# Three moves in the order of ScalarE and VectorE inside a fused attention and linear-mixer loop

## The chip, the cores and the metric

The kernel runs on one core of one Trainium2 chip. The metric is device time in microseconds for one whole execution. Everything is computed in float32.

## The reference, cut to what matters

The reference runs two blocks one after the other. The first has two layers with a mixer each (mLSTM, then retention) and an expert-choice feed-forward. The second block, "hybrid", mixes 512 tokens of width 1024 in three ways side by side, and then has an ordinary gated feed-forward. The change lies in the hybrid mixers:

```python
# attention, 4 heads, two score maps each, blocks of 128 queries
p = softmax(q k^T * scale + bias, causal)
w = p[:, :, 0] - lam * p[:, :, 1]
a_out = w @ v
# gated linear mixer, 4 heads, 8 chunks of 64 tokens
b = cumsum(log_a);  q_dec = q * exp(b);  k_inv = k * exp(-b)
k_end = k * exp(b_last - b);  decay = exp(b_last)
o = (q_dec k_inv^T * causal) v + q_dec @ state
state = state * decay + k_end^T v
# and a multi-scale pooling of 256 channels with a product behind it
```

## The kernel before

`hybrid_mixers` is one block in which each engine has a program of its own, ordered by hand; the engines meet at semaphores only, and each engine's instructions run in order. The attention is cut into 16 units u (4 heads by 4 blocks of 128 queries; block i has (i+1) x 128 keys; the last head's blocks run in reverse order). A unit passes through these stages:

- TensorE `scores(u)` (L2628): two score products into PSUM.
- VectorE (L3031): scale and bias into `s`, two instructions; later `tensor_reduce` (L3037), the row maximum. Between them stands the reciprocal of the unit before (L3035), which waits for that unit's exponentials.
- ScalarE `exponentials(u)` (L2847): two exponentials with row sums.
- ScalarE `make_diag(u)` (L2839): waits for the reciprocal of unit u and makes two diagonal matrices.
- TensorE `turn(u)` (L2638): products of the exponentials with the diagonals, which turn, normalise and subtract at once. It waits for both diagonals, and until the turned copy of unit u-1 is out of the same PSUM bank.
- ScalarE `keep_turned(u)` (L2855): the copy out of that bank.
- TensorE `mix(u)` (L2650): the product with the values.

TensorE's loop is staggered: iteration u runs `scores(u+1)`, one piece of other work, `turn(u-1)`, a second piece, `mix(u-2)`. The other pieces are the products of values (`values`, L2605) in iterations 0 to 3, then those of the linear mixer: `turn_k` (L2657, it turns the decayed keys `k_end`), four `linear_scores` (L2667), eight `outer` (L2677), then the pool products (L2685) and two `linear_mix` (L2694, L2698), and at the end the sums for the norms. The values are evicted from PSUM by ScalarE in `keep_v` (L2829), two in each of the units 0 to 3.

VectorE does its part of the linear mixer behind unit u's maximum: `decays()` in unit 1, `decayed()` (L2970 to L2973) in unit 3, four `mask` (L2977) in units 4 to 6, eight `grow` (L2983, L2986) in units 6 to 10, each waiting for its product on TensorE. `decayed()` multiplies the four-fold exponentials of ScalarE (L2921 to L2924, signal `linear_exp`) with queries and keys; `turn_k` waits for its last product and for all twelve evictions of values. `state(0)`, the zero state of the linear mixer, lies in the room of the layer's input `K.h`, so its memset waits until ten products of values have been evicted. `grow(0)` in unit 6 is the first to read it.

In ScalarE's loop (L2910 to L2941) step u is: the diagonals of unit u-1, the exponentials of unit u, the turned copy of unit u-1, two evictions of values (u below 4), and then what belongs to this step: the exponentials of the decays at u = 3, the copy of the turned keys (L2927) at 4, the copy and square of a finished head (L2860, L2862) at 5, 9 and 13, the pool's and the linear mixer's copies at 10 to 12, and the logarithm and root of the first norms at 14. After the loop come the diagonals and the turned copy of the last unit.

After the block, the stage "hout" multiplies the mixed output with its weights and takes over all engines.

Of the kernel before, what the change touches and what calls it, by code (L numbers as in the profile page):

```python
# [33 lines left out]
LT, CT = LAT // P, CTX // P  # L34
# [2507 lines left out]
def hybrid_mixers(nc, K, dram, feed, f, v, mixed, T, sig):  # L2542
# [10 lines left out]
    NUM = len(units)  # L2553
    with ExitStack() as ctx:
# [15 lines left out]
        state = lambda n: K.h[:, 4 + n // 2, (n % 2) * W:(n % 2 + 1) * W]  # L2570
# [8 lines left out]
        with nc.Block() as block:  # L2579
# [245 lines left out]
            def _(act):  # L2825
                def keep_v(t):
                    c, tt = divmod(t, LT)
                    act.wait_ge(sig["hv"], t + 1)
                    act.activation(v[:, tt, c * CHUNK_COLS:(c + 1) * CHUNK_COLS], ps[:, t % 2, 0:CHUNK_COLS],  # L2829
                                   ACT.Copy).then_inc(sig["v"], 1)  # L2830

                def keep_bias(h):
                    act.wait_ge(sig["reversed"], h + 1)
                    act.activation(bias[:, h], ps[:, 4 + h % 2], ACT.Copy).then_inc(sig["bias"], 1)

                def make_diag(u):
                    act.wait_ge(sig["inverse"], u + 1)
                    for m in range(2):
                        act.activation(diag[:, u % 2, m], (K.ident, minus)[m][:], ACT.Copy,  # L2839
                                       scale=inverse[:, u % 2, m:m + 1]).then_inc(sig["diag"], 1)  # L2840

                def exponentials(u):
                    h, i = units[u]
                    act.wait_ge(sig["top"], u + 1)
                    for m in range(2):
                        sv = s[:, u % 3, m, 0:(i + 1) * P]
                        act.activation(sv, sv, ACT.Exp, bias=top[:, u % 2, m:m + 1],  # L2847
                                       accum_out=total[:, u % 2, m:m + 1]).then_inc(sig["exp"], 1)

                def keep_turned(u):  # L2850
                    h, i = units[u]
                    act.wait_ge(sig["turned"], u + 1)
                    if u >= 2:
                        act.wait_ge(sig["mixed"], u - 1)
                    act.activation(wt[:, u % 2, 0:i + 1].rearrange("p j c -> p (j c)"), ps[:, 6, 0:(i + 1) * P],  # L2855
                                   ACT.Copy).then_inc(sig["turned_out"], 1)

                def keep_head(h):
                    act.wait_ge(sig["mixed"], LT * (h + 1))
                    act.activation(mixed[:, h], ps[:, 7], ACT.Copy).then_inc(sig["out"], 1)  # L2860
                    act.wait_ge(sig["out"], h + 1)
                    act.activation(head_sq(h), halves(mixed[:, h]), ACT.Square).then_inc(sig["head_squared"], 1)  # L2862
# [13 lines left out]
                def keep_pool(t):  # L2876
                    act.wait_ge(sig["pool_product"], t + 1)
                    act.activation(mixed[:, 6 + t], ps[:, (t + 1) % 2], ACT.Copy,
                                   scale=K.col("pool_scale", t)).then_inc(sig["pool_out"], 1)
# [27 lines left out]
                keep_bias(2)  # L2907
                keep_bias(3)

                for u in range(NUM):  # L2910
                    if u >= 1:
                        make_diag(u - 1)
                    exponentials(u)
                    if u >= 1:
                        keep_turned(u - 1)
                    if u < 4:
                        keep_v(4 + 2 * u)
                        keep_v(5 + 2 * u)
                    if u == 3:
                        act.wait_ge(sig["decays"], 1)  # L2920
                        act.activation(q_dec[:], b[:], ACT.Exp)  # L2921
                        act.activation(k_inv[:], b[:], ACT.Exp, scale=-1.0)
                        act.activation(k_end[:], to_end[:], ACT.Exp)
                        act.activation(decay[:], by_chunk(b)[:, :, C - 1], ACT.Exp).then_inc(sig["linear_exp"], 1)  # L2924
                    if u == 4:
                        act.wait_ge(sig["k_turned"], 1)
                        act.activation(z[:], ps[:, 0], ACT.Copy).then_inc(sig["k_tok"], 1)  # L2927
                    if u % LT == 1 and u > LT:
                        keep_head(u // LT - 1)
                    if u == 10:  # L2930
                        keep_pool(0)
                    if u == 11:
                        keep_pool(1)
                        keep_linear(0)
                    if u == 12:
                        keep_linear(1)
                    if u == 14:
                        act.wait_ge(sig["first_summed"], 1)
                        act.activation(root[0:96], ps[0:96, 1], ACT.Ln, bias=K.col("eps")[0:96]).then_inc(sig["first_log"], 1)
                        act.wait_ge(sig["first_log"], 1)  # L2940
                        act.activation(root[0:96], root[0:96], ACT.Exp, scale=-0.5).then_inc(sig["first_root"], 1)  # L2941
                make_diag(NUM - 1)
                keep_turned(NUM - 1)
                keep_last(0)
                keep_last(1)
# [9 lines left out]
            def _(dve):  # L2955
                step = Steps(dve, sig["dve"])
# [18 lines left out]
                def mask(h):  # L2975
                    dve.wait_ge(sig["linear_scores"], h + 1)
                    dve.tensor_tensor(att[:, h].rearrange("p (t c) -> p t c", c=P),  # L2977
                                      ps[:, (h + 1) % 2].rearrange("p (t c) -> p t c", c=P),
                                      T["causal"][:].unsqueeze(1).to_broadcast([P, LT, P]), ALU.mult).then_inc(sig["masked"], 1)
# [45 lines left out]
                for u, (h, i) in enumerate(units):  # L3025
                    if u >= 3:
                        dve.wait_ge(sig["turned"], u - 2)
                    n0, n = (3 - i) * P, (i + 1) * P
                    for m in range(2):
                        dve.wait_ge(sig["scores"], 2 * u + m + 1)  # L3030
                        dve.scalar_tensor_tensor(s[:, u % 3, m, 0:n], ps[:, 2 + 2 * (u % 2) + m, 0:n], rq[:, i * H + h, m:m + 1],  # L3031
                                                 bias[:, h, n0:n0 + n], ALU.mult, ALU.add).then_inc(sig["biased"], 1)
                    if u >= 1:
                        dve.wait_ge(sig["exp"], 2 * u)
                        dve.reciprocal(inverse[:, (u - 1) % 2], total[:, (u - 1) % 2]).then_inc(sig["inverse"], 1)  # L3035
                    dve.wait_ge(sig["biased"], 2 * u + 2)
                    dve.tensor_reduce(top[:, u % 2], s[:, u % 3, :, 0:n], AX_X, ALU.max, negate=True).then_inc(sig["top"], 1)  # L3037
                    if u == 0:
                        log_sigmoid()
                    elif u == 1:  # L3040
                        decays()
                    elif u == 3:
                        dve.wait_ge(sig["v"], 3 * LT - 2)
                        step(dve.memset(state(0), 0.0))
                        decayed()
                    elif u == 4:
                        mask(0)
                    elif u == 5:
                        mask(1)
                        mask(2)  # L3050
                    elif u == 6:
                        mask(3)
                        grow(0)
                    elif 7 <= u < 10:
                        grow(2 * (u - 7) + 1)
                        grow(2 * (u - 6))
                    elif u == 10:
                        grow(7)
                        dve.sem_inc(sig["states"], 1)
                    elif u == 13:  # L3060
                        dve.wait_ge(sig["linear_squared"], 2)
                        dve.wait_ge(sig["silu"], 1)
                        for m in range(2):
                            dve.scalar_tensor_tensor(mixed[:, 4 + m], mixed[:, 4 + m], K.col("gla_norm_g"), f[:, 10 + m],
                                                     ALU.mult, ALU.mult).then_inc(sig["linear_gated"], 1)
# [280 lines left out]
```

## Time and profile before

| | |
|---|---|
| time, median of 3 runs | 2787.76 us (2786.32 to 2788.07) |
| the profiled execution's own time | 2796.32 us |
| its span in the trace | 2794.5 us |
| mean granted TensorE clock | 0.966 |
| PE (TensorE) busy | 2557.3 us, 92% |
| PEld (weight load) busy | 1822.2 us, 65% |
| DVE (VectorE) busy | 1113.7 us, 40% |
| ACT (ScalarE) busy | 419.1 us, 15% |
| POOL (GpSimd) busy | 241.2 us, 9% |

PE, DVE, ACT and POOL name the engines in the views. Times in a timeline are microseconds from the span's start. A bracket at the end of a row tells how long the engine stood idle before it and what released it. The granted clock is a share of TensorE's full 2.4 GHz; its other level is 0.50, which is 1.2 GHz. The hybrid mixers take the stretch from about 2165 to 2318 us, and their loop over the units begins at about 2192.

### The profile page before, as it was taken

What the parts mean: (1) busy time and instruction counts of PE and PEld (TensorE: products, weight loads), DVE (VectorE), ACT (ScalarE), POOL (GpSimd) and SP (SyncE); (2) the same over time, 40 slices, a digit from 0 to 9 for tenths busy, and PEclk for the clock granted to TensorE, in tenths of its full rate; (3) what the DMA queues carried; (4) which work ended last, traced back from release to release, by engine and by line L of the source; (5) the groups of instructions that cost most, each with busy time, mean ns of one, the idle gap of its engine ahead of it and who ended that gap; (6) DMA issues with size and microseconds to landing.
All of it is one profiled execution on the core that took longest, in us unless ns stands there. A gap on an engine that the chain in (4) does not pass through costs nothing. (4 is left out here: it accounts for less than half of the span.)

```text
span 2794.5 us, 53289 instructions
## 1 busy us (share of the span) xinstructions
PE 2557.3 (92%) x23915; PEld 1822.2 (65%) x23915; DVE 1113.7 (40%) x1968; ACT 419.1 (15%) x942; POOL 241.2 (9%) x219
## 2 busy tenths in 40 slices
PE   7999989699999988999799699888879998999999
PEld 3587655488887754688436465444448767788888
DVE  4652644411111115337655423223244345534451
ACT  2112531300000002001231200000010342110000
POOL 0000001122223200001100100000010301000000
PEclk9999999799999999999899899999999979999999
DMA  7351325699999991115345699999942200322211
GB/s 305 125 175 57 118 91 225 237 385 402 402 402 400 398 387 75 61 60 145 105 144 218 238 415 417 416 417 416 417 194 78 81 1 2 120 91 88 96 73 62
DMA packets 111804, 596.57 MB, mean 213 GB/s; under 512 B 13249, under 2 KB 36737, under 8 KB 48041
## 3 DMA queue, kind: packets, MB, share of 16 engines
q1 hardware_dynamic: 96200, 560.19, 51.2%
q0 software_dynamic: 12000, 22.48, 3.2%
q10 hardware_dynamic: 3376, 10.49, 0.9%
q8 instruction: 189, 3.10, 0.5%
q14 instruction: 39, 0.31, 0.0%
HBM read 575.96 MB, written 16.10 MB: 212 GB/s over the span
## 5 line engine op out<-in xcount | busy, mean ns | idle before, releaser
L1227 PE MATMUL moe_ps<-room,moe_xs 128*32 128x256 f32 x9984 | 580.8, 382 | 61.5 <-DMA room<-in_experts 45.3
L1227 PEld LDWEIGHTS moe_ps<-room,moe_xs 128*32 128x32 f32 x9984 | 394.4, 110 | 245.3 <-DMA room<-in_experts 63.8
L1227 PE MATMUL moe_ps<-room,moe_hid_t 128*32 128x256 f32 x4720 | 270.4, 380 | 7.3 <-DMA room<-in_experts 7.1
L1227 PEld LDWEIGHTS moe_ps<-room,moe_hid_t 128*32 128x32 f32 x4720 | 182.9, 110 | 92.5 <-DMA room<-in_experts 17.3
L1469 DVE TENSOR_TENSOR moe_hid<-moe_silu,moe_ps 128x512 f32<-128x512 f32 x32 | 22.0, 688 | 367.8 <-PE moe_ps L1227 358.9
L1421 DVE SCALAR_TENSOR_TENSOR x_feat<-moe_ps,mod,x_feat 128x512 f32<-128x512 f32 (+1 forms) x160 | 104.7, 717 | 119.8 <-PE moe_ps L1295 119.6
L1374 ACT ACTIVATE moe_silu<-moe_ps 128x512 f32<-128x512 f32 x32 | 19.1, 597 | 768.5 <-PE moe_ps L1227 750.6
L1493 DVE TENSOR_SCALAR moe_y<-moe_ps,moe_gates 128x256 f32<-128x256 f32 x42 | 17.7, 478 | 256.8 <-PE moe_ps L1227 256.8
L1263 POOL DMA_INDIRECT acc<-moe_y,moe_rows_id x42 | 69.1, 1645 | 335.9 <-DVE moe_y L1493 327.3
L1912 PE MATMUL mlstm_psg<-h_feat,room 128*128 128x384 f32 x256 | 90.4, 497 | 1.3 <-ACT room L2008 1.3
L1684 PE MATMUL v_ps<-room,h_feat 128*128 128x256 f32 x384 | 85.9, 382 | 0.0
L561 PE MATMUL ffg_ps<-h_feat,feed_f_slots 128*128 128x256 f32 x352 | 81.9, 385 | 1.4 <-DVE h_feat L764 0.9
L561 PE MATMUL ffu_ps<-h_feat,feed_f_slots 128*128 128x256 f32 x352 | 80.1, 380 | 1.9 <-PEq L488 1.4
L1684 PEld LDWEIGHTS v_ps<-room,h_feat 128*128 128x128 f32 x384 | 72.0, 190 | 13.1 <-issue 3.7
L561 PEld LDWEIGHTS ffg_ps<-h_feat,feed_f_slots 128*128 128x128 f32 x352 | 67.8, 193 | 13.0 <-issue 2.5
L561 PEld LDWEIGHTS ffu_ps<-h_feat,feed_f_slots 128*128 128x128 f32 x352 | 66.7, 190 | 11.7 <-issue 1.8
L1912 PEld LDWEIGHTS mlstm_psg<-h_feat,room 128*128 128x128 f32 x256 | 46.1, 190 | 32.2 <-issue 4.3
L1295 PE MATMUL moe_ps<-moe_onehot,moe_alone_y 32*128 32x512 f32 x512 | 64.0, 613 | 2.6 <-DVE x_feat L1421 1.8
L1183 POOL DMA_INDIRECT moe_rows<-h_rows,moe_rows_id x32 | 30.7, 958 | 386.5 <-DVE moe_xs L1450 345.9
L561 PE MATMUL ffd_ps<-ff,feed_f_slots 128*128 128x256 f32 x264 | 58.6, 380 | 1.9 <-PEq L488 1.4
L561 PEld LDWEIGHTS ffd_ps<-ff,feed_f_slots 128*128 128x128 f32 x264 | 50.0, 190 | 9.4 <-issue 1.8
L2400 PE MATMUL ret_pss<-room 128*128 128x512 f32 x96 | 46.8, 633 | 6.7 <-DVE reta_prob L2492 5.3
(682 smaller groups left out, 3857.4 us busy)
## 6 DMA issues: line engine op xcount, KB each, us to landing
room<-in_experts SPq DMA_DIRECT2D x365, 1024.0 KB, 28.2
x_feat<-in_ada_w SPq DMA_DIRECT2D x16, 1024.0 KB, 5.4
moe_slot<-in_experts SPq DMA_DIRECT2D x12, 1024.0 KB, 27.6
feed_f_slots<-in_ffn_gate SPq DMA_DIRECT2D x11, 1024.0 KB, 4.9
feed_f_slots<-in_ffn_up SPq DMA_DIRECT2D x11, 1024.0 KB, 4.8
feed_f_slots<-in_ffn_down SPq DMA_DIRECT2D x8, 1408.0 KB, 6.1
room<-in_ada_w SPq DMA_DIRECT2D x10, 1024.0 KB, 5.4
qk_ada_w<-in_ada_w SPq DMA_DIRECT2D x8, 1024.0 KB, 4.9
```

The costliest lines, as they stand in the source:

```text
L561: mm = pe.matmul(bank(c, b), lhs, mov, start=(begin and k == 0), stop=(k == hk - 1), skip_group_check=True)
L1183: pool.indirect_dma_start(out=rows[:, g], out_offset=None, in_=h_rows, in_offset=bass.IndirectOffsetOnAxis(rows_id[:, g, e:e + 1], 0)).the ...
L1227: mm = pe.matmul(group_ps(part, g)[32 * q:32 * q + 32], turned[:, k * GROUP:(k + 1) * GROUP], weights[:, m, q], start=(k == 0 and g != 1), ...
L1263: pool.indirect_dma_start(out=acc, out_offset=bass.IndirectOffsetOnAxis(rows_id[:, g, e:e + 1], 0), in_=y[:, g], in_offset=None, compute_o ...
L1295: mm = pe.matmul(ps[:, place(u), 0:span(u)], result[quad, g, (dt % 2) * P:(dt % 2 + 1) * P], onehot[quad, which, g, 0:span(u)], start=(beg ...
L1374: ins = act.activation(silu[:, 0:2].rearrange("p g c -> p (g c)"), lat_ps(GATE), ACT.Silu)
L1421: return dve.scalar_tensor_tensor(xv, ps[:, where, 0:span(u)], K.mod[:, layer, r, 5 * KT + dt, :], xv, ALU.mult, ALU.add)
L1469: ins = dve.tensor_tensor(hid[:, 0:2].rearrange("p g c -> p (g c)"), silu[:, 0:2].rearrange("p g c -> p (g c)"), lat_ps(UP), ALU.mult)
L1493: ins = dve.tensor_scalar(y[:, g], group_ps(DOWN, g), gates[:, g, e, :], None, ALU.mult)
L1684: mm = pe.matmul(product(u)[:, i], K.h[:, k, (m + i) * P:(m + i + 1) * P], feed.slot(c)[:, k], start=(k == 0), stop=(k == kt - 1), skip_gr ...
L1912: mm = pe.matmul(ps_g[:, 0:TOK // 2], w[:, k], K.h[:, k, a:a + TOK // 2], start=(k == 0), stop=(k == KT - 1), skip_group_check=True)
L2400: pe.matmul(ps_s[:, u % 4], k[:, h, j * P:(j + 1) * P], q[:, h], start=True, stop=True).then_inc(sig["scores"], 1)
```

## The change

It has three parts. In ScalarE's loop the four exponentials of the decays move from step 3 to step 2. In VectorE's loop the wait for ten evictions and the memset of `state(0)` move from unit 3 to unit 5, so `decayed()` no longer stands behind them. And from unit 5 on ScalarE makes the diagonals of unit u right behind the exponentials of unit u, ahead of the turned copy of unit u-1 and of the rest of the step; in step 5 it makes those of unit 4 and of unit 5. The single `make_diag(NUM - 1)` after the loop goes, as it is now in the loop.

```diff
--- before.py
+++ after.py
@@ -2907,16 +2907,19 @@
                 keep_bias(2)
                 keep_bias(3)
 
+                SOON = 5
                 for u in range(NUM):
-                    if u >= 1:
+                    if 1 <= u <= SOON:
                         make_diag(u - 1)
                     exponentials(u)
+                    if u >= SOON:
+                        make_diag(u)
                     if u >= 1:
                         keep_turned(u - 1)
                     if u < 4:
                         keep_v(4 + 2 * u)
                         keep_v(5 + 2 * u)
-                    if u == 3:
+                    if u == 2:
                         act.wait_ge(sig["decays"], 1)
                         act.activation(q_dec[:], b[:], ACT.Exp)
                         act.activation(k_inv[:], b[:], ACT.Exp, scale=-1.0)
@@ -2939,7 +2942,6 @@
                         act.activation(root[0:96], ps[0:96, 1], ACT.Ln, bias=K.col("eps")[0:96]).then_inc(sig["first_log"], 1)
                         act.wait_ge(sig["first_log"], 1)
                         act.activation(root[0:96], root[0:96], ACT.Exp, scale=-0.5).then_inc(sig["first_root"], 1)
-                make_diag(NUM - 1)
                 keep_turned(NUM - 1)
                 keep_last(0)
                 keep_last(1)
@@ -3040,12 +3042,12 @@
                     elif u == 1:
                         decays()
                     elif u == 3:
-                        dve.wait_ge(sig["v"], 3 * LT - 2)
-                        step(dve.memset(state(0), 0.0))
                         decayed()
                     elif u == 4:
                         mask(0)
                     elif u == 5:
+                        dve.wait_ge(sig["v"], 3 * LT - 2)
+                        step(dve.memset(state(0), 0.0))
                         mask(1)
                         mask(2)
                     elif u == 6:
```

## Rows read from the trace of the kernel before

**Rows 1.** page, part 2: TensorE's granted clock in 40 slices, tenths
```profile
PEclk9999999799999999999899899999999979999999
```

**Rows 2.** windows: stretch, length; busy us and count per engine; PEclk; DMA share, GB/s
```profile
2168.00:2230.80 62.80, 59.44 (x287) 44.71 (x284) 20.38 (x34) 23.20 (x59) 23.75 (x20) 1.00 0.22 76
2230.80:2268.30 37.50, 36.12 (x130) 27.58 (x131) 14.71 (x33) 12.12 (x37) 0.00 (x0) 0.50 0.01 2
2268.30:2315.00 46.70, 41.57 (x272) 28.66 (x270) 20.89 (x42) 27.64 (x74) 0.00 (x0) 1.00 0.00 1
```

**Rows 3.** timeline of PE: start, us, engine, line, op, tiles, count [idle before <-releaser]
```profile
2221.67 1.50 PE L2638 MATMUL hym_ps<-hym_diag,hym_s 128*128 128x128 f32 x12
...
2231.01 1.11 PE L2657 MATMUL hym_ps<-ident,hym_yd 128*128 128x128 f32 x4 [3.31 <-DVE hym_yd L2973]
2232.33 3.79 PE L2638 MATMUL hym_ps<-hym_diag,hym_s 128*128 128x128 f32 x16 [0.20 <-ACT hym_diag L2839]
```

**Rows 4.** timeline of ACT, around the end of unit 3
```profile
2217.58 0.38 ACT L2829 ACTIVATE hy_v<-hym_ps 128x256 f32<-128x256 f32 x1 [2.80 <-PE hym_ps L2605]
...
2226.66 0.38 ACT L2829 ACTIVATE hy_v<-hym_ps 128x256 f32<-128x256 f32 x1 [2.69 <-PE hym_ps L2605]
2226.95 0.62 ACT L2921 ACTIVATE hym_ya<-hym_b 128x512 f32<-128x512 f32 x1
...
2228.50 0.20 ACT L2924 ACTIVATE hym_decay<-hym_b 128x8 f32<-128x8 f32 x1
```

**Rows 5.** timeline of DVE, the first decayed product
```profile
2228.81 0.69 DVE L2971 SCALAR_TENSOR_TENSOR hym_ya<-hym_ya,hy_f 128x512 f32<-128x512 f32 x1 [10.46 <-ACT hym_decay L2924]
```

**Rows 6.** timeline of PE, sixteen products of L2638 at full clock
```profile
2291.62 2.05 PE L2638 MATMUL hym_ps<-hym_diag,hym_s 128*128 128x128 f32 x16
```

**Rows 7.** timelines of DVE and PE, from grow(0) to turn(6), and iteration 11
```profile
2255.63 0.42 DVE L2983 TENSOR_TENSOR hym_low<-hym_ps,hyt_heads 128x256 f32<-128x256 f32 x1 [2.46 <-PE hym_ps L2677]
...
2256.61 1.41 DVE L3031 SCALAR_TENSOR_TENSOR hym_s<-hym_ps,hym_rq,hym_bias 128x512 f32<-128x512 f32 x2
...
2258.87 2.93 PE L2638 MATMUL hym_ps<-hym_diag,hym_s 128*128 128x128 f32 x12 [0.97 <-ACT hym_diag L2839]
...
2279.22 1.13 PE L2628 MATMUL hym_ps<-hy_f 64*128 64x512 f32 x4
```

**Rows 8.** PE's late waits; DVE's reciprocals; waits view, 2195:2325; lines view, L2855
```profile
2296.09 2.05 PE L2638 MATMUL hym_ps<-hym_diag,hym_s 128*128 128x128 f32 x16 [1.12 <-ACT hym_diag L2839]
...
2300.97 1.60 PE L2638 MATMUL hym_ps<-hym_diag,hym_s 128*128 128x128 f32 x12 [1.51 <-ACT hym_diag L2839]
...
2306.45 1.16 PE L2638 MATMUL hym_ps<-hym_diag,hym_s 128*128 128x128 f32 x8 [0.94 <-ACT hym_diag L2839]
...
2308.66 0.71 PE L2638 MATMUL hym_ps<-hym_diag,hym_s 128*128 128x128 f32 x4 [0.38 <-ACT hym_diag L2839]
...
2289.71 0.17 DVE L3035 RECIPROCAL hym_inverse<-hym_total 128x2 f32<-128x2 f32 x1 [0.60 <-ACT hym_s L2847]
...
2301.93 0.17 DVE L3035 RECIPROCAL hym_inverse<-hym_total 128x2 f32<-128x2 f32 x1 [1.76 <-ACT hym_s L2847]
...
PE hym_ps L2638 <- ACT hym_diag L2839: 6.3, 8, 1.5
...
L2855 ACT ACTIVATE hym_wt<-hym_ps 128x128 f32<-128x128 f32 (+3 forms) x16 | 7.0, 434 | 30.8 <-PE hym_ps L2638 30.8
```

**Rows 9.** PE timeline, two waits; windows around them and after the mixers
```profile
1331.69 2.85 PE L561 MATMUL rg_ps<-x_feat,rg_s 128*128 128x256 f32 x9 [2.55 <-DVE rg_s L600]
...
460.49 1.07 PE L302 MATMUL mout_ada_ps<-mout_ada_w,cond 128*32 128x256 f32 x16 [2.29 <-DMA mout_ada_w<-in_ada_w]
...
455.00:465.00 10.00, 7.71 (x37) 4.12 (x37) 6.80 (x10) 1.95 (x3) 3.61 (x2) 1.00 0.59 212
1330.00:1335.00 5.00, 3.31 (x11) 2.80 (x12) 4.96 (x5) 0.70 (x2) 5.00 (x3) 0.81 0.32 134
...
2316.00:2323.00 7.00, 3.86 (x9) 2.61 (x9) 4.93 (x8) 0.38 (x1) 0.00 (x0) 0.51 0.00 0
```

## Prediction, made before the change was run

> **What bounds the kernel now.** I started with the page: TensorE is busy 92% of the span and no other engine more than 40%, so an edit of ScalarE's and VectorE's order pays only where TensorE stands idle for them, or runs at its lower clock because of that. The line of the granted clock over 40 slices [rows 1] shows 9 or 8 tenths nearly everywhere. One of the few sevens is the 33rd slice, about 2236 to 2305 us, and that is the attention loop that the change rewrites. The windows view cuts it up [rows 2]: until 2230.8 us the granted clock is 1.00 (2.4 GHz), from 2230.8 to 2268.3 it is 0.50 (1.2 GHz), then 1.00 again. In those 37.5 us TensorE is busy 36.12: it is the bound there, at half speed.
>
> The timeline of TensorE tells what came before the fall [rows 3]. After the score products of unit 5 it stands idle from 2227.70 on, for 3.31 us, until turn_k (L2657) starts at 2231.01, released by VectorE's L2973. ScalarE's timeline has the reason [rows 4]: the four exponentials of the decays (L2921 to L2924) stand in unit 3 behind the last eviction of values, so they start at 2226.95 and end at 2228.70, though their inputs were there long before. VectorE had waited 10.46 us for them, starts at 2228.81 and needs about 2.2 us for its three products [rows 5]. So the chain that ends last here is eviction, exponentials, products, turn_k. After it the same kind of work costs double: the 16 products of L2638 take 3.79 us at the low clock and 2.05 at the high one [rows 3, 6].
>
> **Part 1: exponentials a unit sooner.** In unit 2 they follow the eviction that starts at 2217.58 [rows 4], that is at about 2217.9, and end at 2219.7 (1.75 us, the duration of the four). Behind them on ScalarE queue the diagonals of unit 2, the exponentials of unit 3, and the turned copy. They come 1.75 us later, at 2219.6 to 2221.8. TensorE has products of values in hand and wants the diagonals of unit 2 only at 2221.67 [rows 3], so this costs nothing; were that cover gone, it would be 1.75 us.
>
> **Part 2: decayed keys without the wait for values.** VectorE's memset and its wait go from unit 3 to unit 5, where the evictions it waits for are long over: nothing saved, nothing lost by itself (a short memset on an engine that waits then). With part 1 the three products begin at 2219.8 and end at 2222.0 instead of 2231. What is late next for turn_k is its other wait, the last eviction of values, which ends at 2226.66 + 0.38 = 2227.04 [rows 4]. The score products cover that until 2227.6. So turn_k starts at about 2227.6 with no stall: **3.31 us** go, and the diagonals of unit 3, now queued right behind that eviction, are ready at 2227.7, ahead of need.
>
> **The clock.** Without the 3.31 us of idling there is nothing left before 2231 that was followed by a fall. If the clock then stays at 1.00, the 36.12 us of busy time [rows 2] become 18.06, a gain of **18.06 us**. But the faster TensorE runs into VectorE and ScalarE. Take unit 6: grow(0) on VectorE waits for outer(0) and starts at 2255.63, then come the masked scores of unit 7 (1.41 us), the reciprocal, the diagonals, and TensorE goes on at 2258.87 [rows 7]: 3.24 us from grow to turn. At half clock TensorE filled this with other products until 2257.9 and idled 0.97. At full clock these 2.3 us of work take 1.2, so the idle time grows to about 2.0, and 0.3 more by part 3: 2.3 us. The same chain for the next three units, with score masks of 128, 256 and 384 columns instead of 512 and more other products in between, leaves idle times of about 1.1, 0.9 and 0.4 us. These are estimates from the rows, put end to end. New idling is 4.7 us, old idling from turn_k to the end of iteration 10 (2279.2 us, [rows 7]) was 2.35: L2638 waited 6.3 us for diagonals in eight places, and four of them, with 3.95 us, come later [rows 8]. So the stretch from the stall to 2279.2 gains 3.31 + 18.06 + 2.35 - 4.7 = **19.0 us** if the clock holds.
>
> **Part 3: diagonals behind their own unit's exponentials, from unit 5 on.** It adds and removes no instruction: the two diagonals of unit u move ahead of the turned copy of unit u-1 and of whatever follows it. Where the reciprocal is early, this gains. The late rows show it [rows 8]: TensorE waits 1.12, 1.51 and 0.94 us for diagonals whose reciprocals had long been done: the first at 2289.88, 6.2 us before TensorE went on, the third at 2302.10, 4.4 us before. In between ScalarE did evictions, squares and a logarithm. The change lets the first and the third go whole. The second leaves about 0.6, since the head's copy moves too; at the last unit 0.38 becomes about 0.6. Sum: 1.12 + 0.9 + 0.94 - 0.2 = **2.8 us**. Where the reciprocal is late, it costs: ScalarE now waits for it ahead of the turned copy (0.43 us on average, [rows 8]), and TensorE's next turn needs that copy too. This adds 0.25 to 0.55 us in each of units 6 to 9 (it is within the 4.7 above, some 1.5 together). Its bounds are nothing (the copies end in TensorE's shadow) and 0.43 x 10 = 4.3 us (all units from 5 on).
>
> **Sum, clock held:** 19.0 + 2.8 = 21.8 us. The profiled execution took 2796.32 us (span 2794.5), 8.6 above the median of 2787.76; I take the microseconds over as they are: 2766.0.
>
> **Does the clock hold?** This is where I choose. The new idle time of 2.3 us ahead of turn(6) comes at about 2241 us. The trace has a wait of 2.29 us at 458.2 with a clock of 1.00 on both sides, and a wait of 2.55 us at 1329.1 where the clock fell [rows 9]. 2.3 lies between them. I take a fall as likelier than none. How long would it last? After the mixers there is a spell from 2316 to 2323, 7 us [rows 9]. In the loop the present one ended when turn(7), 16 full products, came by; in the new order that is 7 to 10 us behind the idle, and if it isn't enough, the pool and linear products follow at about 17 us. A spell of 7 to 17 us costs half of it, less the idle time that it fills (1.1 to 2.4): 2.4 to 6.1 us. That leaves 15.7 to 19.4 us, and I take the middle, 17.8 us, which is 2770.0.
>
> **Rivals.**
> A, the clock holds: 21.8 us, 2766.0 (with the slack of the replay 2763.5 to 2768.5). For it: the loop from 2268.3 to 2315 holds 1.00 with waits up to 1.51 us [rows 2, 8]. Against it: 2.3 is longer than all of those. The Trainium skill, page "TensorE: Matmul & The Clock Gate", section "Why this matters for your kernels", speaks for this rival: it asks for no idle gaps over about 3 us between bursts of matmuls. By it alone the time would be A's; the 2.55 us wait with its fall [rows 9] doesn't agree.
> B, one short spell: 2770.0 (2768 to 2772).
> C, a long spell: the clock falls again at 2241 or sooner, in the linear scores on 32 rows, and stays for 25 to 35 us as it does now although TensorE was busy throughout [rows 2]. It costs half of that less some 4 us of filled idle time, 8.5 to 13.5, and leaves 8.3 to 13.3 us: 2774.5 to 2779.5.
> D, only the waits go: if the clock falls as before whatever the stall, or the unprofiled runs never had the long spell (they are 8.6 us shorter), there remain 3.31 and up to 2.8 us: 2781.7 to 2784.5.
> E, slower: part 3 is the mechanism. ScalarE stands at the late reciprocal, turned copies and head copies wait behind it, and TensorE idles often enough that the clock stays low until the mixers end near 2300. That is about 57 us at half clock, 28.5 us, less the 4.7 us of idle time that it fills, and 4.3 us of copies on the path: 28.1 against the 21.8 gained, 2794.1. It decides once the low clock lasts over 45 us. Nothing in the rows shows such a length.
>
> **How the numbers follow.** A 0.25, B 0.42, C 0.15, D 0.12, E 0.06. The likeliest is B: 2770.0. The range takes in A with its slack, B and C, 0.82 together: 2763.5 to 2781. Spells elsewhere may begin a little sooner or later when all that follows moves; that is a us or two and lies inside. About 0.2%, 5.6 us, is what a measurement can tell from no change. Faster than 2782.2: A, B, C and the better edge of D, 0.83. Same: the rest of D and a bit of E, 0.12. Slower: 0.05.
>
> **What would show it.** Part 1: L2924 ends near 2220, VectorE's wait at L2971 shrinks from 10.46 to about 7.4. Part 2: L2657 starts without a wait, at 2227.6. Clock: the window from 2230.8 to about 2241 is at 1.00; then a wait ahead of a turn of about 2.3 us, and behind it a spell of 7 to 17 us or none. Part 3: the waits of 1.12 and 0.94 gone, new ones for the copy L2855 or the diagonals in units 6 to 9. The prediction is wrong if 0.50 stands in most of the loop again, or if turn_k waits for something else.

## The result and the profile after

The changed kernel takes 2781.3 us (median of 8, 2776.06 to 2783.13), the kernel before in the same comparison 2791.98 us (median of 8, 2786.32 to 2801.78). The ratio is 0.9962, 95% interval 0.9949 to 0.9974; by the medians the changed kernel is 10.7 us faster. The forecast was 2770.0 with a range up to 2781.0, so the direction was right and the forecast gain of 17.8 us was too large. The profiled execution of the changed kernel has a span of 2779.4 us, against 2794.5 before.

The granted clock on the page of the changed kernel, in the same 40 slices as in [rows 1]. The seven of the 33rd slice, which holds the loop, has become a nine. The 16th and the 23rd slice have a tenth less than before; they lie outside the loop and the change doesn't touch them:

```profile
PEclk9999999799999998999899799999999999999999
```

The windows view of the changed kernel (stretch, its length; busy us and count of PE, PEld, DVE, ACT, POOL; granted clock; DMA share, GB/s):

```profile
2168.00:2245.70 77.70, 75.07 (x391) 56.39 (x388) 32.41 (x58) 32.86 (x87) 24.71 (x21) 1.00 0.20 67
2245.70:2255.90 10.20, 10.20 (x40) 8.04 (x40) 3.37 (x9) 3.05 (x11) 0.00 (x0) 0.51 0.00 1
2255.90:2300.00 44.10, 40.41 (x264) 27.83 (x264) 20.93 (x42) 27.27 (x74) 0.00 (x0) 1.00 0.00 1
```

Against [rows 2], the low clock starts 15 us later and lasts 10.2 us instead of 37.5. TensorE's timeline of the same kernel, with the rows that answer to [rows 3], [rows 6], [rows 7] and [rows 8]:

```profile
2228.69 0.66 PE L2657 MATMUL hym_ps<-ident,hym_yd 128*128 128x128 f32 x4
2229.19 1.95 PE L2638 MATMUL hym_ps<-hym_diag,hym_s 128*128 128x128 f32 x16
...
2245.32 2.36 PE L2638 MATMUL hym_ps<-hym_diag,hym_s 128*128 128x128 f32 x12 [2.37 <-ACT hym_wt L2855]
...
2251.92 3.78 PE L2638 MATMUL hym_ps<-hym_diag,hym_s 128*128 128x128 f32 x16
...
2259.96 0.68 PE L2638 MATMUL hym_ps<-hym_diag,hym_s 128*128 128x128 f32 x4 [1.24 <-ACT hym_wt L2855]
...
2264.60 1.13 PE L2638 MATMUL hym_ps<-hym_diag,hym_s 128*128 128x128 f32 x8 [0.75 <-ACT hym_wt L2855]
...
2282.43 2.05 PE L2638 MATMUL hym_ps<-hym_diag,hym_s 128*128 128x128 f32 x16
...
2286.64 1.58 PE L2638 MATMUL hym_ps<-hym_diag,hym_s 128*128 128x128 f32 x12 [0.84 <-ACT hym_wt L2855]
...
2290.98 1.06 PE L2638 MATMUL hym_ps<-hym_diag,hym_s 128*128 128x128 f32 x8
...
2293.55 0.68 PE L2638 MATMUL hym_ps<-hym_diag,hym_s 128*128 128x128 f32 x4 [0.85 <-ACT hym_wt L2855]
```

turn_k (L2657) starts without a wait. Ahead of turn(6) there is a new wait of 2.37 us, for the turned copy L2855 behind the diagonals, and the low clock begins about half a us after its end. Of the late waits, those of 1.12 and 0.94 us are gone; the one of 1.51 has become 0.84, and the one of 0.38 has become 0.85. The chain behind the new wait, from VectorE's and from ScalarE's timeline:

```profile
2241.72 0.42 DVE L2985 TENSOR_TENSOR hym_low<-hym_ps,hyt_heads 128x256 f32<-128x256 f32 x1 [1.02 <-PE hym_ps L2677]
...
2244.03 0.15 DVE L3037 RECIPROCAL hym_inverse<-hym_total 128x2 f32<-128x2 f32 x1
```

```profile
2244.22 0.40 ACT L2839 ACTIVATE hym_diag<-ident,hym_inverse 128x128 f32<-128x128 f32 x1 [2.40 <-DVE hym_inverse L3037]
...
2244.82 0.36 ACT L2855 ACTIVATE hym_wt<-hym_ps 128x256 f32<-128x256 f32 x1
```

The exponentials of unit 6 end at 2241.8. Their reciprocal stands on VectorE behind the wait for an outer product, `grow(0)` and the masked scores of unit 7, and runs at 2244.03 only. The diagonals and the copy follow, and turn(6) starts at 2245.32.

The exponentials of the decays and the first decayed product (timelines, answering to [rows 4] and [rows 5]):

```profile
2218.63 0.38 ACT L2829 ACTIVATE hy_v<-hym_ps 128x256 f32<-128x256 f32 x1 [2.80 <-PE hym_ps L2605]
2218.91 0.62 ACT L2924 ACTIVATE hym_ya<-hym_b 128x512 f32<-128x512 f32 x1
...
2220.47 0.20 ACT L2927 ACTIVATE hym_decay<-hym_b 128x8 f32<-128x8 f32 x1
```

```profile
2220.71 0.69 DVE L2973 SCALAR_TENSOR_TENSOR hym_ya<-hym_ya,hy_f 128x512 f32<-128x512 f32 x1 [7.34 <-ACT hym_decay L2927]
```

The exponentials of the decays stand in unit 2, and VectorE's wait for them is 7.34 us instead of 10.46.

To compare profiles I use one length: **the loop**, from the start of the score products of unit 0 to the first product of "hout" behind the mixers. Its two ends in TensorE's timeline, for the kernel before:

```profile
2191.52 0.49 PE L2628 MATMUL hym_ps<-hy_f 64*128 64x128 f32 x4
...
2318.67 3.75 PE L561 MATMUL hout_ps<-hy_mixed,feed_h_slots 128*128 128x256 f32 x8 [3.50 <-PEq L94]
```

and for the changed one:

```profile
2192.58 0.49 PE L2628 MATMUL hym_ps<-hy_f 64*128 64x128 f32 x4
...
2303.54 3.75 PE L561 MATMUL hout_ps<-hy_mixed,feed_h_slots 128*128 128x256 f32 x8 [3.50 <-PEq L94]
```

That is 127.15 us before and 110.96 after: 16.2 us, 5.5 more than the times show. This difference was the first question.

### The profile page after: what moved, and what is told of

The parts are those of the page before. It is cut to its first block and busy times, and to the rows that moved or that the text cites. A ratio compares the mean times of both kernels' runs of the same rounds, so it can differ in the third digit from the quotient of the medians.

```text
span 2779.4 us, 53289 instructions
## 1 busy us (share of the span) xinstructions
PE 2542.9 (91%) x23915; PEld 1696.6 (61%) x23915; DVE 1113.5 (40%) x1968; ACT 418.1 (15%) x942; POOL 240.9 (9%) x219
## 5 line engine op out<-in xcount | busy, mean ns | idle before, releaser
L1227 PE MATMUL moe_ps<-room,moe_xs 128*32 128x256 f32 x9984 | 567.1, 382 | 68.3 <-DMA room<-in_experts 54.0
L1227 PEld LDWEIGHTS moe_ps<-room,moe_xs 128*32 128x32 f32 x9984 | 311.2, 110 | 324.0 <-DMA room<-in_experts 78.8
L1227 PEld LDWEIGHTS moe_ps<-room,moe_hid_t 128*32 128x32 f32 x4720 | 148.6, 110 | 125.9 <-DMA room<-in_experts 18.3
```

What stands on the lines that cost most here:

```text
L1227: mm = pe.matmul(group_ps(part, g)[32 * q:32 * q + 32], turned[:, k * GROUP:(k + 1) * GROUP], weights[:, m, q], start=(k == 0 and g != 1), ...
```

## Experiments

### Is the profile of before typical?

The kernel before, unchanged, was profiled five more times, and in e1 it was also timed against itself; the changed kernel was profiled once more.

> The kernel before, unchanged, profiled and timed once more. Theory 1 (the low-clock spell in the loop varies from execution to execution, and the first profile caught a long one): the spell that starts after the stall ahead of turn_k is well under 37.5 us here, 7 to 30 us, and the profiled execution is shorter than 2794.5 us by about half of the difference. Theory 2 (the spell is always 37.5 us, and the gain was lost elsewhere): again 37.5 us, 2794 us or so. Timed against itself: ratio 1.000 within its interval under both.

> The kernel before, one more look. Theory 1: the stall of 3.31 us again, and behind it either a long spell of low clock (loop near 127 us) or a short one followed by a second ahead of turn(6) (near 118 us); both lengths occur. Rival: the first profile was an exception, and the loop is near 118 us nearly always; then the timed gain would be near 7 us.

> The kernel before, one of three more looks at the length of its loop. If long and short spells of the low clock are about as frequent, as a timed gain of 11 us between 6.9 (short) and 16.2 (long) would have it, the three looks hold at least one loop near 127 us and one near 118. If the long one is rare: all three near 118 to 120.

> As for the look before this one: a loop near 127 us with a spell of over 30 us, or near 118 to 120 us with one of 3.4 us behind the stall and another ahead of or behind turn(6).

> As for the two looks before this one: a loop near 127 us, or one near 118 to 120 us; a length between them would mean that there are more than two kinds.

> The changed kernel, one more look. Theory 1: turn_k without a wait, the wait of 2.37 us ahead of turn(6), a spell of about 3.4 to 10.2 us behind it or none; loop 106 to 112 us. Rival (the spell can be long here too): over 115 us.

| kernel | loop, us | low clock in the loop |
|---|---|---|
| before, first profile | 127.15 | 37.5 us |
| before, e1 | 117.86 | 3.4 and 10.2 |
| before, e11 | 119.47 | 3.4, 3.4 and 10.2 |
| before, e13 | 119.47 | 3.4, 3.4 and 10.2 |
| before, e14 | 117.87 | 3.4 and 10.2 |
| before, e15 | 122.49 | 10.2, 3.4 and 10.2 |
| changed, first profile | 110.96 | 10.2 |
| changed, e12 | 110.97 | 10.2 |

In every profile another spell begins in the wait of 3.50 us at the loop's end, where TensorE has no work of the loop left. The table leaves it out, and so does what is said of the clock in the loop below.

The windows view of e1 (columns as above):

```profile
2168.00:2226.60 58.60, 55.02 (x264) 41.75 (x256) 20.43 (x37) 18.24 (x51) 23.26 (x19) 1.00 0.19 67
2226.60:2230.00 3.40, 2.74 (x14) 2.73 (x13) 0.28 (x1) 1.39 (x6) 0.00 (x0) 0.52 0.00 0
2230.00:2243.60 13.60, 12.50 (x81) 9.25 (x80) 8.57 (x17) 6.50 (x18) 0.00 (x0) 1.00 0.01 2
2243.60:2253.80 10.20, 9.29 (x34) 7.36 (x35) 5.00 (x13) 4.17 (x13) 0.00 (x0) 0.51 0.00 1
```

and its timeline of TensorE:

```profile
2225.96 0.66 PE L2657 MATMUL hym_ps<-ident,hym_yd 128*128 128x128 f32 x4 [3.31 <-DVE hym_yd L2973]
2227.28 3.40 PE L2638 MATMUL hym_ps<-hym_diag,hym_s 128*128 128x128 f32 x16 [0.66 <-ACT hym_diag L2839]
...
2244.51 2.93 PE L2638 MATMUL hym_ps<-hym_diag,hym_s 128*128 128x128 f32 x12 [2.01 <-ACT hym_diag L2839]
```

The stall of 3.31 us is the same in all six. What follows isn't. In e1 the clock is low from 2226.6, back at 2230.0, and falls a second time at about 2243.8, in a wait of 2.01 us ahead of turn(6), which in the first profile had been 0.97 at half clock. The spell of 37.5 us occurred once in the six. The mean of the six loops is 120.7 us, so against 110.96 the loop gains 9.8 us on average, beside 10.7 in the times. Agreement to a microsecond is partly luck: the six loops spread over 9.3 us, and what their spans hold outside the loop goes from 2662.3 to 2668.8 us. The expectation that the long and the short kind would be about equally frequent was wrong: there are more than two lengths, and most are near the short end. The changed kernel had the same 10.2 us both times. Timed against itself, the kernel before gave a ratio of 0.9994 (0.9984 to 1.0003).

The extra spell of 3.4 us in e11, e13 and e15 has no wait ahead of it. The windows view of e15 around it:

```profile
2231.60:2241.80 10.20, 9.65 (x38) 7.84 (x38) 3.46 (x10) 3.69 (x12) 0.00 (x0) 0.51 0.00 2
2241.80:2245.30 3.50, 3.50 (x25) 2.82 (x24) 0.96 (x2) 0.88 (x5) 0.00 (x0) 0.97 0.02 5
2245.30:2248.70 3.40, 3.40 (x13) 1.67 (x12) 2.46 (x5) 2.08 (x5) 0.00 (x0) 0.52 0.00 0
```

The clock comes back at about 2242 and falls again some 3.4 us later, with TensorE busy for all of the 3.50 us between. In e11 and e13 it falls again after about 6.8 us at full clock, and there too TensorE was busy throughout. In the nine profiles of kernels in which the clock held behind turn_k there is no such spell. So a fall need not have a wait right before it; why it comes in three of the six and not in the others was not found.

### Parts 1 and 2, and part 3, alone

```diff
-                    if u == 3:
+                    if u == 2:
                         act.wait_ge(sig["decays"], 1)
...
                     elif u == 3:
-                        dve.wait_ge(sig["v"], 3 * LT - 2)
-                        step(dve.memset(state(0), 0.0))
                         decayed()
```

with the memset in unit 5, as in the change.

> Parts 1 and 2 alone (exponentials in unit 2, memset in unit 5), the old order of the diagonals. Theory 1: no wait ahead of turn_k; the idle time ahead of turn(6) is about 2.1 us instead of 2.37, since the turned copy no longer stands behind the diagonals; a short spell of the low clock or none; the late waits of 1.1, 1.5 and 0.9 us are back. Timed 7 to 14 us faster than before. Rival (the order of the diagonals brings most of it): under 4 us faster.

Part 3 alone is the changed kernel with these edits undone.

> Part 3 alone (diagonals behind their own unit's exponentials from unit 5), the exponentials of the decays and the memset where they were. Theory 1: the stall of 3.3 us ahead of turn_k and the low clock behind it remain; the late waits shrink from 3.95 to about 1.7 us; copies behind late reciprocals cost up to 1.5 us, mostly hidden at the low clock. Timed between 1 us slower and 3 us faster. Rival: most of the 10.6 us.

Part 1 alone leaves the memset in unit 3.

> Part 1 alone: the exponentials of the decays in unit 2, the memset and its wait still in unit 3. If part 2 is worth nothing: the memset runs while VectorE waits for the exponentials anyway, turn_k has no wait, and the loop is as long as with parts 1 and 2, 112.5 us, or up to 5 us less without a low clock. If the wait for ten evictions had held the keys: a wait ahead of turn_k remains.

Parts 1 and 2: 2783.15 us, ratio 0.9969 (0.9957 to 0.9982), loop 112.51. Part 3: ratio 0.9997 (0.9988 to 1.0006), loop 126.24, with the stall of 3.31 us, a spell of 37.5 us and a second one of 3.4. The rival, that the order of the diagonals brings most of it, falls. Part 1 alone, profiled once and not timed against before, has a loop of 112.52, so part 2 is worth nothing. The timeline of VectorE in that run shows why:

```profile
2216.00 0.27 DVE L3044 MEMSET h_feat<- 128x256 f32 x1 [5.77 <-ACT hy_v L2829]
2217.64 0.69 DVE L2971 SCALAR_TENSOR_TENSOR hym_ya<-hym_ya,hy_f 128x512 f32<-128x512 f32 x1 [1.38 <-ACT hym_decay L2924]
```

The memset ends before the exponentials do, and VectorE waits 1.38 us more for them.

Part 3 as it acts in the change is the step from 112.51 to 110.96, both with one spell of 10.2 us: 1.55 us, too little for the times to show.

### The clock without the wait, and the wait without the clock

Useless products fill the stall of the kernel before. No wait is taken away; one, for the eleventh eviction of values, is added, so that the products start when their PSUM bank is free:

```diff
                 def turn_k():
+                    pe.wait_ge(sig["v"], 3 * LT - 1)
+                    for n in range(7):
+                        pe.matmul(ps[:, 0, 0:256], K.ident[:], f[:, n % 4, 0:256], start=True, stop=True)
                     pe.wait_ge(sig["decayed"], 1)
```

> The kernel before, with seven products of 128x256 (their result is thrown away) that TensorE does during the stall ahead of turn_k. No wait of the kernel is removed. From the score products of unit 0 to the first product behind the mixers the profile of before took 127.15 us with the long spell and 117.86 with the short one. Theory 1 (the clock makes most of the difference): the granted clock is 1.00 ahead of turn(6), turn_k starts as late as before within 0.3 us, and the loop takes 113 to 117.5 us; timed 3 to 8 us faster than before. Rival (the gain is the waits themselves): no change or up to 0.5 us slower.

The view counts each of these float32 products as two instructions, so seven are x14. In a first form, e4, they would have read `K.h`, where VectorE's memset of `state(0)` writes at that time. That form has no time; e5 reads `f` and `K.ident` instead.

Timeline of TensorE (lines from L2656 on stand three lower than in the kernel before):

```profile
2231.07 3.29 PE L2656 MATMUL hym_ps<-hy_f,ident 128*128 128x256 f32 x14
2234.44 0.66 PE L2660 MATMUL hym_ps<-ident,hym_yd 128*128 128x128 f32 x4
2235.76 2.05 PE L2638 MATMUL hym_ps<-hym_diag,hym_s 128*128 128x128 f32 x16 [0.66 <-ACT hym_diag L2842]
```

turn_k starts 39.49 us after the first scores (2194.95 here), and in the first profile of before it was 39.49 too: the stall is as long as ever. The 16 products behind it take 2.05 us instead of 3.79, and the clock is at 1.00 until a spell of 3.4 us at 2251, behind the 2.01 us wait ahead of turn(6). The loop is 114.45 us, 6.3 shorter than the mean of before. Timed, the kernel that does more work is faster: 2785.24 us, ratio 0.9976 (0.9965 to 0.9986), which is 4 to 10 us. The lower clock in the loop is thus worth about 6 us in this kernel. Not all of that is the spell right behind the stall: behind the 2.01 us wait e5 has a spell of 3.4 us, and e1, e11, e13, e14 and e15 have 10.2 there. In the change the clock brings less, since there, too, 10.2 us follow: of the 9.8 us of the loop, 3.3 are the stall and 1.55 part 3, and the remaining 4.9 are put down to the clock by subtraction. It fits the sum of low clock in the loop, 20.4 us on average before and 10.2 after, of which half is 5.1.

The same for the new wait ahead of turn(6), in the changed kernel, with four products behind the wait for `grow(0)`:

```diff
+                    if u == 7:
+                        pe.wait_ge(sig["grown"], 1)
+                        for n in range(4):
+                            pe.matmul(ps[:, 1, 0:256], K.ident[:], f[:, n, 0:256], start=True, stop=True)
                     if 1 <= u <= NUM:
                         turn(u - 1)
```

> The changed kernel, with four products of 128x256 (result thrown away) that TensorE does in its idle time ahead of turn(6). Theory 1: no low clock in the loop at all; the wait for the turned copy stays where it was, but the loop takes 105 to 108 us instead of 110.96; timed 2 to 5 us faster than the changed kernel, ratio to before 0.9945 to 0.9955. Rival (TensorE at half clock hides in the waits, the spell of 10.2 us costs nothing): 110.5 to 111.5 us.

Its timeline of TensorE:

```profile
2243.81 1.99 PE L2798 MATMUL hym_ps<-hy_f,ident 128*128 128x256 f32 x8
2246.24 1.58 PE L2638 MATMUL hym_ps<-hym_diag,hym_s 128*128 128x128 f32 x12 [0.44 <-ACT hym_wt L2859]
```

From 2200 to 2297 us the clock is 1.00. turn(6) starts 52.74 us after the first scores, exactly as in the changed kernel, and the loop is 107.58 us instead of 110.96. The spell of 10.2 us therefore costs 3.4 us. By times this is 2778.35 us, ratio 0.9951 (0.9935 to 0.9967). That interval overlaps the changed kernel's, so the 3.4 us rest on the profiles: one of e6, against two of the changed kernel that agree within 0.01 us.

### Taking the new waits away

VectorE computes the reciprocals of units 6 to 9 before it waits for an outer product: that of unit 6 ahead of `grow(0)`, those of 7 to 9 between the two `grow` of their unit. `invert(u)` waits for the exponentials of unit u and computes its reciprocal; behind the masked scores of units 7 to 10 it is left out (not shown in this cut):

```diff
                     elif u == 6:
                         mask(3)
+                        invert(6)
                         grow(0)
                     elif 7 <= u < 10:
                         grow(2 * (u - 7) + 1)
+                        invert(u)
                         grow(2 * (u - 6))
```

> The changed kernel, with VectorE's reciprocals of units 6 to 9 ahead of the grow that waits for its product, instead of behind it and behind the masked scores of the next unit. Theory 1: the waits of 2.37, 1.24 and 0.75 us ahead of turn(6), turn(8) and turn(9) shrink to under 0.5 us each, the clock holds at 1.00, and the loop takes 102 to 106 us; timed 5 to 8 us faster than the changed kernel, ratio to before 0.9930 to 0.9945. Rival (VectorE's chain of grow steps takes the place of the reciprocal): waits of the same sum behind L2985 or L2988, 109 to 111 us.

The waits ahead of turn(6), turn(8) and turn(9) shrink to 0.20, 0 and 0, as expected. Not expected were a wait ahead of turn(7) and a spell of 3.4 us behind it:

```profile
2248.85 3.08 PE L2638 MATMUL hym_ps<-hym_diag,hym_s 128*128 128x128 f32 x16 [1.56 <-ACT hym_wt L2855]
```

It waits for the turned copy of unit 6, which ScalarE makes behind the diagonals of unit 7. The loop is 105.16 us, the time 2775.17 us, ratio 0.9940 (0.9922 to 0.9957).

The other way to shorten them is to keep the old order of the diagonals where the reciprocal is late (`SOON = 10` in the changed kernel).

> The changed kernel with SOON = 10: units 5 to 9 keep the old order of the diagonals, those from 10 on have the new one. Theory 1: the wait ahead of turn(6) is 2.0 us instead of 2.37, with a spell of about 10 us behind it; the late gain stays. Loop 109.6 to 110.6 us against 110.96, timed 0 to 1.5 us faster than the changed kernel. Rival (the new order pays from unit 5 on): slower than 111 us.

The loop is 109.83 us, with a wait of 2.00 us ahead of turn(6) and a spell of 10.2 us again; the time is 2780.33 us, ratio 0.9961 (0.9945 to 0.9976). Both together:

> Reciprocals of units 6 to 9 sooner, and SOON = 10. With the reciprocals sooner alone the turned copy of unit 6 still stood behind the diagonals of unit 7 and TensorE waited 1.56 us for it. Theory 1: that wait becomes 1.0 to 1.2 us, nothing else changes in the loop; 104 to 105 us against 105.16, less if the low clock doesn't come (102.5 to 103.5). Ratio to before 0.993 to 0.9945. Rival (the old order of the diagonals in units 6 to 9 is worse once the reciprocals come early, since copies of heads stand ahead of them): 105.5 to 107 us.

TensorE's timeline, and the windows view of the loop:

```profile
2241.46 1.60 PE L2638 MATMUL hym_ps<-hym_diag,hym_s 128*128 128x128 f32 x12
...
2246.54 2.05 PE L2638 MATMUL hym_ps<-hym_diag,hym_s 128*128 128x128 f32 x16 [1.14 <-ACT hym_diag L2839]
```
```profile
2200.00:2292.00 92.00, 87.85 (x542) 66.24 (x538) 43.78 (x88) 49.56 (x143) 14.94 (x13) 1.00 0.07 24
```

No wait ahead of turn(6), 1.14 us ahead of turn(7), and the clock holds until the wait at the loop's end: 103.47 us. This version takes 2772.86 us (2771.35 to 2776.61), ratio 0.9940 (0.9927 to 0.9954). It beats the kernel before by 17.6 us by the medians of its comparison. It is 8.4 below the changed kernel's median, which comes from another comparison; the loops differ by 7.5.

## Why the prediction was wrong

**Parts 1 and 2** came as forecast. The exponentials end at 2220.7 on a time axis that is 1.06 us later than before (2219.7 was expected), and turn_k waits for nothing. The last eviction ends at 2228.10, 0.6 us ahead of it, as forecast. The memset is worth nothing (112.51 and 112.52).

**Part 3** was sized well. The late waits: 2.8 us expected, 112.51 - 109.83 = 2.7 measured; the two that remain are 0.84 and 0.85 us where about 0.6 was expected for each. The copies behind late reciprocals: 1.5 expected in four units, 110.96 - 109.83 = 1.1 measured.

**Does the clock hold?** It fell where it was expected to, behind a wait of 2.37 us (2.3 forecast), for 10.2 us (7 to 17), at a cost of 3.4 us (2.4 to 6.1). Case B is what the profile shows. Here waits of 2.37 us (changed kernel) and 2.00 us (e8) had a fall behind them, while the wait of 2.29 us in [rows 9] had none, so the length of a wait alone doesn't decide it. The Trainium skill, page "TensorE: Matmul & The Clock Gate", section "Why this matters for your kernels", asks for no idle gaps over about 3 us. Against reading that as a safe limit the two measured falls decide.

**The replay at full clock** was 2.2 us too short: 127.15 - 21.8 = 105.35, and e6, with the clock held, has 107.58. One us of it is idle time: the first four waits are 2.37, 1.31, 1.25 and 0.75 us, together 5.7 instead of 4.7, if the filled one counts as a wait. Another 1.1 us is work. The prediction halved the 36.12 us of busy time, though its own rows have 2.05 us at full clock for what takes 3.79 at the low one, a factor of 0.54. From the score products of unit 5 to those of iteration 11, waits taken out, TensorE needs 46.56 us in the first profile of before and 29.62 in e6: 16.9 us saved where 18.06 was written. For the profiled pair the forecast, 17.8, was 1.6 over the measured 16.2. (The middle of 15.7 and 19.4 is 17.55, not 17.8; that slip is small.)

**The step that failed** is "18.06 us", the clock's term of the sum, together with "I take the microseconds over as they are". It was priced from one execution, whose low clock of 37.5 us was the longest of six. The others had 13.6 to 23.8 us and loops 4.7 to 9.3 us shorter; what makes a spell long in one execution and short in another stays open. Without the stall (3.31) and part 3 (2.8 - 1.5), the 17.8 us hold 13.2 for the clock, net of new idle time; by the same subtraction the first pair of profiles shows 11.3, and the mean of the six 4.9. With the mean loop of 120.7 us the same working gives 17.8 - 6.4 = 11.4 us, beside 10.7 measured. The prediction had the hint: the profiled execution was 8.6 us above the median, and case D names that the unprofiled runs may lack the long spell. It gave this 0.12 and paired it with the loss of the whole clock gain, where the profiles show a partial loss. Case C's price, 8.3 to 13.3 us, holds the measured gain, but by another mechanism than C's: the changed kernel had no long spell.

A further 4.2 us of the distance between 2770.0 and 2781.3 is the reference: the median of three runs was 2787.76, that of eight 2791.98. The times of before spread over 15 us and those of the changed kernel over 7.

**Rivals.** A: the clock didn't hold; e6 shows that holding it is worth 3.4 us. C: not seen in the changed kernel, though e11, e13 and e15 show, in the kernel before, a fall right behind a linear score product (L2667) with TensorE busy. D: its time, 2781.7 to 2784.5, lies nearest to the measured 2781.3, but only because of the shifted reference. Its gain was 3.3 to 6.1 us against 10.7 measured, and e5 gains about 6 us with no wait removed. E: copies behind late reciprocals cost 1.1 us, and nothing near 28.

## What to carry to other kernels

A wait of TensorE may cost more through the clock behind it than through the wait itself: here 4.9 us beside 3.3. Useless products in the gap measure that part without removing the wait. Such a cost must not be priced from one profiled execution: the same stall of 3.31 us was followed by 13.6 to 37.5 us of low clock in the loop. When TensorE gets faster, look for the next gap where it meets a chain through the other engines. Here the chain held a reciprocal behind a wait for an unrelated product, and moving it ahead shortened the loop by 5.8 us (e7), part of it through the clock, where the order of the diagonals and copies had brought 1.55.

## What the runs showed of the hardware

The same program, with the same stall of 3.31 us, had low clock in its loop for 13.6, 17.0, 23.8 or 37.5 us from one execution to the next, and in the longest spell TensorE was busy for 36.12 of the 37.5 us. A kernel with seven more 128x256 products was faster than the one without them (ratio 0.9976). Waits of 2.00 us (e8) and 2.37 us had a fall of the granted clock at or behind their end, and waits of 1.31 us in e6 and 1.14 us in e9 had none; at 1.56 us (e7) there was a short one. In e15 the clock fell some 3.4 us after it had come back, with TensorE busy throughout; in e11 and e13 after about 6.8 us.
